# Values of the new rows by plain fp32 matmuls in four column groups, ahead of the weight split

## What was changed

The `vs` fills of chunks 1 to 3 no longer use the split parts. They multiply `h_own` (the normalised-to-be rows in plain fp32, 16 columns of weights) with `w_raw`, 64 weight columns into each of four groups of 16 PSUM partitions, and VectorE moves the four groups out with a scale. As `w_lo` overwrites `w_raw`, the subtraction of a v chunk now waits for its `vs` fill. In the list of fills `vs` moves: chunk 1 from behind `q_fills(1)` (fill 22) to before it (fill 20); chunk 2 from fill 44 to 38; chunk 3 from fill 59 to 56. The split of chunk 5 of the load order, which is v chunk 1, moves from after fill 18 to after fill 20, and the second streaming step from 58 to 59. The `vs` fill of chunk 0 stays.

```diff
-FILLS += q_fills(0) + k_fills(2) + q_fills(1) + [("vs", 1)] + v_fills(1, range(NT)) + q_fills(2) + q_fills(3) + k_fills(3)
-FILLS += k_fills(4) + k_fills(5) + [("vs", 2)] + v_fills(2, range(NT))
-FILLS += k_fills(6) + k_fills(7) + [("vs", 3)] + v_fills(3, range(NT)) + _z
+FILLS += q_fills(0) + k_fills(2) + [("vs", 1)] + q_fills(1) + v_fills(1, range(NT)) + q_fills(2) + q_fills(3) + k_fills(3)
+FILLS += [("vs", 2)] + k_fills(4) + k_fills(5) + v_fills(2, range(NT))
+FILLS += k_fills(6) + [("vs", 3)] + k_fills(7) + v_fills(3, range(NT)) + _z
...
-STREAM_AT = [(44, 46, 47), (58, 62, 63)]
+STREAM_AT = [(44, 46, 47), (59, 62, 63)]
...
-SPLIT_AT = {3: 11, 5: 18, 6: 27, 9: 38, 10: 49, 11: 56}
+SPLIT_AT = {3: 11, 5: 20, 6: 27, 9: 38, 10: 49, 11: 56}
...
@@ TensorE, fill
-                if n and n == first_fill(c):
-                    if is_split(c):
-                        pe.wait_ge(wlo_done, splits_before(c) + 1)
-                    else:
-                        pe.wait_ge(w_loaded[i], 16 * w_turn(c))
+                if n and n == first_fill(c) and is_raw(FILLS[n]):
+                    pe.wait_ge(w_loaded[i], 16 * w_turn(c))
+                if n and is_split(c) and n == first_split_fill(c):
+                    pe.wait_ge(wlo_done, splits_before(c) + 1)
...
+                elif kind == "vs" and FILLS[n][1]:
+
+                    for k in range(KD):
+                        for j in range(4):
+                            mm = pe.matmul(bank[32 * j:32 * j + DS, b, 0:HD], h_own[:, k, OWN:MINE],
+                                           w_raw[i][:, k, HD * j:HD * j + HD], start=(k == 0), stop=(k == KD - 1),
+                                           skip_group_check=True)
...
@@ VectorE, mine_diag (once, after fill 11), split, fill
+                for j in range(4):
+                    dve.tensor_copy(x_rn[32 * j:32 * j + DS, :], x_rs[0:DS, new]).then_inc(rn_copied, 1)
...
                 dve.wait_ge(whi_done, splits_before(c) + 1)
+                if CHUNKS[c][0] == "v":
+                    dve.wait_ge(fill_ready, AT["vs", CHUNKS[c][1]] + 1)
...
+                elif kind == "vs" and FILLS[n][1]:
+
+                    q = FILLS[n][1]
+                    rows = slice(2 * DS * (q // 2), 2 * DS * (q // 2) + DS)
+                    dve.wait_ge(fill_ready, n + 1)
+                    dve.wait_ge(rn_copied, 4)
+                    for j in range(4):
+                        at, group = NCOL * (q % 2) + HD * j, slice(32 * j, 32 * j + DS)
+                        last = dve.tensor_scalar(v_new[rows, at:at + HD], bank[group, b, 0:HD], x_rn[group, 0:1], None, ALU.mult)
+                    last.then_inc(moved_dve, 1)
```

More of the change, by code:

```diff
@@ L144, in first_fill, with is_raw, first_split_fill @@
     return next(n for n in range(len(FILLS)) if chunk_of(FILLS[n]) == c)
+def is_raw(fill):
+    return fill[0] in ("q", "z") or (fill[0] == "vs" and fill[1] > 0)
+def first_split_fill(c):
+    return next(n for n in range(len(FILLS)) if chunk_of(FILLS[n]) == c and not is_raw(FILLS[n]))
 def last_fill(c):
@@ L276, in build @@
         scale_mine = sb("scale_mine", [P, MINE], F32)
+        x_rn = sb("x_rn", [P, 1], F32)
         v_new = sb("v_new", [3 * DS, W], F32)
@@ L428, in build @@
         stored, k_stored, lf_stored = sem("stored"), sem("k_stored"), sem("lf_stored")
-        sums_zero = sem("sums_zero")
+        sums_zero, rn_copied = sem("sums_zero"), sem("rn_copied")
         def w_place(c):
@@ L464, in wait_moved @@
                 eng.wait_ge(moved_dve, n + 1 - sum(BY_ACT[:n + 1]))
-        def lows_before(n):
-            return sum(2 for f in FILLS[:n] if f[0] == "vs")
         def halves(n):
@@ L1204, in fill @@
                 kind, b = FILLS[n][0], fill_bank(n)
-                lows = lows_before(n)
-                if lows and kind == "vs":
-                    wait_moved(dve, max(m for m in range(n) if FILLS[m][0] == "vs"))
                 if kind in ("q", "z"):
@@ L1239, in fill @@
                         if i:
-                            dve.wait_ge(low_added, q + 1)
+                            dve.wait_ge(low_added, 1)
                         dve.tensor_copy(part, bank[2 * DS:3 * DS, b, cols]).then_inc(low_moved, 1)
-                        dve.wait_ge(low_moved, lows + i + 1)
+                        dve.wait_ge(low_moved, i + 1)
                         dve.tensor_tensor(part, bank[0:DS, b, cols], part, ALU.add).then_inc(summed, 1)
-                        dve.wait_ge(summed, lows + i + 1)
+                        dve.wait_ge(summed, i + 1)
                         scale = x_rs[0:DS, new]
```

## The computation

```python
def project(h, w_in, b_f):
    u = jnp.einsum("btd,de->bte", h, w_in)
    ...
    qa, ka, va, fa, za, qb, kb, vb, zb = jnp.split(u, idx, axis=-1)
    ...

def reference(x_prompt, x_sample, cache_fox_k, ...):
    hp = rmsnorm(xp, norm_g[l])            # 1024 prompt rows
    qa, ka, va, logf, za, qb, kb, vb, zb = project(hp, w_in[l], b_f[l])
    oa, ob = prompt_attention(qa, ka, va, logf, qb, kb, vb)
    ...
    hs = rmsnorm(xs, norm_g[l])            # 16 new rows of each stream
    qa, ka, va, logf, za, qb, kb, vb, zb = project(hs, w_in[l], b_f[l])
    oa, ob = sample_attention(...)         # against a cache of 2048 rows
```

## Where the time went without the edit

| | |
|---|---|
| median of 3 runs | 342.2 us |
| span of the profiled execution (core 5, the slowest) | 339.2 us |
| spans of the 8 cores | 336.0 to 339.2 us |
| TensorE matmul busy | 330.2 us, 97% |
| VectorE busy | 157.5 us, 46% |
| ScalarE busy | 116.3 us, 34% |
| share of the chain that ended last | PE 88%, DMA 5%, issue 2%, DVE 1% |
| the 64 matmuls of all `vs` fills (L693) | 2% of that chain |
| all that TensorE is seen to wait for | 3.2 us, longest single wait 1.7 us |

### Its profile

How to read it: one execution, slowest core, us unless ns; L and a number is a source line. 1 busy time by engine, 2 the same in 40 slices (tenths; PEclk the granted TensorE clock), 3 DMA queues, 4 the chain that set the end, 5 groups by cost and what they waited for, 6 DMA issues and landing times.

```text
span 339.2 us, 6452 instructions; the slowest of 8 cores (336.0 to 339.2 us)
## 1 busy us (share of the span) xinstructions
PE 330.2 (97%) x2762; PEld 297.6 (88%) x2762; DVE 157.5 (46%) x287; ACT 116.3 (34%) x206; POOL 28.8 (9%) x53
## 2 busy tenths in 40 slices
PE   8998999999999999999999999999999999999993
PEld 8987999999897997997995989989969988999762
DVE  1848714859611515114413427328418472754144
ACT  3649673243311612020200454233204352521122
POOL 8201514000000000000000000300000000300000
PEclk9997999999999999999999999999999999999998
DMA  7998941585120034324003879660008948990002
GB/s 164 301 317 293 279 166 64 185 222 213 34 92 2 2 93 156 124 74 175 2 1 124 240 265 295 229 156 2 0 2 247 309 189 238 313 339 8 0 2 70
DMA packets 15663, 50.74 MB, mean 150 GB/s; under 512 B 3769, under 2 KB 6969, under 8 KB 11530
## 3 DMA queue, kind: packets, MB, share of 16 engines
q1 hardware_dynamic: 15490, 50.06, 46.4%
q10 hardware_dynamic: 144, 0.26, 0.2%
HBM read 48.54 MB, written 1.77 MB: 148 GB/s over the span
## 4 chain that ended last, share of the span: by engine, by line
PE 88%; DMA 5%; issue 2%; SPq 2%; DVE 1%; ACT 0%; POOLq 0%; POOL 0%; DVEq 0%
PE bank L714 27%; PE bank L705 25%; PE bank L687 10%; DMA x_raw<-in_x_all 5%; PE bank L755 4%; PE bank L777 4%; PE bank L802 3%; PE bank L693 2%; PE bank L855 2%; PE bank L826 2%; PE bank L894 2%; PE bank L750 1%; PE bank L917 1%; SPq L532 1%; PE bank L844 1%
## 5 line engine op out<-in xcount | busy, mean ns | idle before, releaser
L705 PE MATMUL bank<-w_hiR,hT_hi 128*128 128x256 f32 (+1 forms) x224 | 66.9, 299 | 1.2 <-DVE hT_lo L1169 1.0
L705 PE MATMUL bank<-w_hiR,hT_lo 128*128 128x256 f32 (+1 forms) x224 | 63.6, 284 | 0.0
L705 PE MATMUL bank<-w_loR,hT_hi 128*128 128x256 f32 (+1 forms) x224 | 63.5, 284 | 0.0
L714 PE MATMUL bank<-hT_hi,w_hiR 128*128 128x346 f32 (+1 forms) x144 | 48.2, 335 | 0.0
L705 PEld LDWEIGHTS bank<-w_hiR,hT_hi 128*128 128x128 f32 x224 | 43.0, 192 | 5.5 <-DVE hT_lo L1169 2.9
L714 PE MATMUL bank<-hT_hi,w_loR 128*128 128x346 f32 (+1 forms) x144 | 46.4, 322 | 0.0
L714 PE MATMUL bank<-hT_lo,w_hiR 128*128 128x346 f32 (+1 forms) x144 | 46.2, 321 | 0.0
L705 PEld LDWEIGHTS bank<-w_loR,hT_hi 128*128 128x128 f32 x224 | 42.9, 192 | 0.0
L705 PEld LDWEIGHTS bank<-w_hiR,hT_lo 128*128 128x128 f32 x224 | 42.8, 191 | 0.0
L1268 DVE TENSOR_TENSOR kT<-bank,scale_all 128x346 f32<-128x346 f32 (+1 forms) x24 | 12.2, 512 | 49.3 <-PE bank L714 45.1
L1003 ACT ACTIVATE v_nat<-bank,x_rs 128x256 f32<-128x256 f32 x32 | 15.2, 474 | 48.5 <-PE bank L705 48.5
(11 more groups left out here) (229 smaller groups left out, 558.0 us busy)
## 6 DMA issues: line engine op xcount, KB each, us to landing
w_C<-in_w_cat SPq DMA_DIRECT2D x8, 1024.0 KB, 9.6
k_buf<-in_cache_k SPq DMA_DIRECT2D x8, 1024.0 KB, 8.1
v_buf<-in_cache_v SPq DMA_DIRECT2D x8, 1024.0 KB, 11.5
w_rawR<-in_w_cat SPq DMA_DIRECT2D x6, 1024.0 KB, 7.7
x_nat<-in_x_nat SPq DMA_DIRECT2D x8, 512.0 KB, 10.5
x_raw<-in_x_all SPq DMA_DIRECT2D x4, 512.0 KB, 8.8
x_raw<-in_x_all SPq DMA_DIRECT2D x2, 1024.0 KB, 15.4
w_rawR<-in_w_cat SPq DMA_DIRECT2D x4, 264.0 KB, 8.8
```

The costliest lines, as they stand in the source:

```text
L705: mm = pe.matmul(bank[:, b, 0:wide], h[:, k, t * P:t * P + P], w[:, k, 0:wide], start=(k == 0 and m == 0), stop=(k == KD - 1 and m == 2))
L714: mm = pe.matmul(bank[:, b, 0:end - first], w[:, k, cols], h[:, k, first:end], start=(k == 0 and m == 0), stop=(k == KD - 1 and m == 2))
```

## Measured

Change in run time: +1.0%.

The changed kernel takes 344.6 us (median of 5 runs, 343.95 to 346.43) against 342.2 us for the kernel before. The ratio is 1.010, with a 95% interval of 1.007 to 1.0129, so by it the changed kernel is slower by 2.4 to 4.4 us; the two medians by themselves lie 2.4 us apart. The span of the profiled execution is 342.2 us, on core 3.

The account below looks back on a forecast made before the run. TensorE, busy 97% of the span, was taken to bound the kernel. Chunk 1's +2.8 us and −1.0 for chunks 2 and 3 gave +1.8 on 342.2: 344.0 us, 8 times in 10 between 341.6 and 346.3.

Parts of the forecast that it names:

- Chunk 1 loses 2.8 us: First tile of v chunk 1: split queued behind the first pair's exponentials, so it starts at about 95.0 instead of 92.16.
- Each new fill saves about 0.5 us: Three changed fills on TensorE: each takes 1.0 to 1.9 us, estimated 1.45, instead of 1.97.
- Chunks 2 and 3 give 1.0 us and nothing waits: Chunks 2 and 3: six and three k fills, over 11 us, remain between split and first tile; together −1.0 us.
- The clock: TensorE's clock falls in the hole at chunk 1: some 3 us more, 347 us in total.
- the way to much worse: Unfavourable case: a clock that falls in the hole adds some 3 us, giving 347 us.
- The likeliest case, +1.8 us: Whole kernel: +2.8 us for chunk 1 and −1.0 for chunks 2 and 3, from 342.2 to 344.0 us.

## Review

### Why the prediction was right

The main cause of the loss: the split of v chunk 1 was moved from after fill 18 to after fill 20, for both engines that make it. ScalarE's part, the copy to `w_hi`, needs only the loaded weights and could have run in idle time; at its new place it stands behind the exponentials of the first attention pair. VectorE's subtraction, the q eviction behind it and TensorE's first tile of the chunk all wait in a row, and TensorE, the engine that bounds the kernel, has a hole of 2.3 us. With this one copy put back alone, all else as changed, the kernel took 341.6 us beside 341.0 for the kernel before, and the ratio fell from 1.010 (1.007 to 1.0129) to 1.001 (0.9987 to 1.0033). The new fill used for chunk 1 alone gave 345.0 us beside the same 341.0, the whole loss; used for chunks 2 and 3 alone, 341.0 us, none of it.

Point by point:

- **Chunk 1 loses 2.8 us.** Measured: +2.83 us from the first scores to the chunk's first tile (8.17 to 11.00 us), on every core. The chain was as forecast: exponentials, copy 1.90 us, subtraction 2.29 us, eviction 0.6 us. The prediction did not see that the second q fill would wait 0.88 us for its bank: VectorE's eviction of the new fill out of it stands behind the masks of the pair. TensorE so reached the hole later than forecast, which did not move the hole's end. With the copy put back this shows: 0.88 us over the kernel before are left, as the fill saves 0.95 us, the q fills take 1.24 us more from start to end, and 0.58 us more pass before the first tile. The Trainium skill, "PSUM — Partial Sum Buffer", section "Engine vs sequencer instructions", says that the queues of ScalarE and VectorE are strict FIFO. The traces agree: the copy sat behind the exponentials, starting at 89.36 us, while ScalarE had been idle for 9.75 us before them.
- **Each new fill saves about 0.5 us.** Mis-sized: the fill took 1.01 us, not 1.45, and saved 0.95 us. The estimate lay midway between bounds from another step, with 64 records of twice the columns (1.95 us); the lower bound came true: with half the columns the 64 records took about half the time. Each record of 64 columns takes 15.8 ns. A q fill's record of 144 columns takes 123 ns (32 records in 3.93 us), in proportion 55 ns for 64 columns; so the four column groups are worth a factor of 3.5. The Trainium skill, "TensorE: Matmul & The Clock Gate", section "Measured speedup vs the span model", gives 2.38 for three column tiles of 512 columns; this case's 3.5 for four, an estimate in proportion, agrees in kind: in both the gain is somewhat below the number of tiles.
- **Chunks 2 and 3 give 1.0 us and nothing waits.** The saving was larger, 0.88 us and 1.35 us, the second with 0.48 us of an old wait that vanished. But the step that nothing waits there failed: 1.64 us came back before the transposes of the second streaming step, 1.48 of it a wait, so the net was −0.59 us. The prediction looked only at the splits of these chunks, not at the streaming step that was moved one fill later beside them. Two things met there. TensorE came to the transposes 3.1 us sooner after the step's scores (12.7 instead of 15.9 us), as the fill of chunk 3 and the values of a pair no longer stood in between; and VectorE's scan, which the transposes need, stood behind a small move that waited for TensorE. With the scan put ahead of that move, and the copy put back as well, the wait fell from 1.5 to 0.2 us and the kernel took 339.8 us beside 341.0 for the kernel before.
- **The clock.** The prediction had it as the way to much worse, some 3 us more. It happened on 4 of 8 cores in the profiled execution and cost 1.5 us there, half of what was priced; with the copy put back, and the hole at 0.34 us, it happened on none. As the slowest core counts, it is in the measured time. The likeliest case, +1.8 us, was thus short of the measured +2.4 to +4.4 us by this and by the scan; the larger saving of the fills made up part.

So the mechanism of the main loss was right and its size too, but that the whole sum came near is in part luck, as errors offset each other: chunks 2 and 3 saved 1.2 us more than forecast, and 1.6 us before the transposes took that back.

### What to carry to other kernels

When a step that two engines share is moved for the sake of one, move only the half that has to move: the copy needed nothing that was new, only the subtraction did. In kernels whose engines all walk one list, a new place in the list means a new place in every engine's queue; read for each of them what stands directly ahead there and what that waits for. A saving on the bounding engine also brings forward its next meeting with another engine, and counts only once that engine has been checked for as much slack: here the slack before the transposes was 1.0 us, and TensorE came 3.1 us sooner.

### What the runs showed of the hardware

The clock fell after a short hole, and not on every core. Waits of 0.88 and 2.29 us, with 2.7 us of work between them, were followed by a granted clock of 0.50 for 3 to 4 us on 4 of 8 cores in the changed kernel and on 7 of 8 with chunk 1 alone; in the changed kernel it fell after 0.1 us (core 5) to 1.3 us (core 0) of matmuls at full clock behind the second wait. The cores where it did not fall had the same holes to within 0.02 us. With waits of 0.88 and 0.34 us it fell on none of the 8, in each of the two kernels that had them. What decides between the cores was not tried, and it stays open.
